# A weight ring of nine blocks instead of ten, with the expert pairs in loops on two engines

**Profiler page.** One profiled execution on the slowest core, in us unless ns is written; L12 is line 12 of the kernel. 1 busy time (PEld: TensorE's weight loads), 2 busy tenths in 40 slices (PEclk: granted clock), 3 DMA queues, 4 the chain that ended last, 5 costly groups with the idle time before them and its releaser, 6 DMA issues.

```text
span 853.6 us, 9625 instructions
## 1 busy us (share of the span) xinstructions
PE 771.8 (90%) x3765; PEld 371.1 (43%) x3765; DVE 233.1 (27%) x531; ACT 151.5 (18%) x389; POOL 63.5 (7%) x126
## 2 busy tenths in 40 slices
PE   3799788999999999887899996999999999996794
PEld 1345554536544444233234544554744344442331
DVE  0004344455201010000335046455701101010046
ACT  0201223213111111011112113223311011110120
POOL 0000001001000011001000030000200001101000
PEclk9699699999999999999999996999999999999998
DMA  8999970269999999999999999621189999999971
GB/s 306 387 321 401 388 265 1 99 259 392 420 419 415 418 420 418 418 421 412 419 389 381 386 400 417 261 99 28 72 324 417 422 417 417 420 418 416 418 319 50
DMA packets 78530, 287.46 MB, mean 337 GB/s; under 512 B 6508, under 2 KB 12140, under 8 KB 62100
## 3 DMA queue, kind: packets, MB, share of 16 engines
q1 hardware_dynamic: 74452, 275.60, 81.5%
q10 hardware_dynamic: 2880, 7.03, 2.1%
q0 software_dynamic: 1152, 4.19, 1.2%
HBM read 278.99 MB, written 7.82 MB: 336 GB/s over the span
## 4 chain that ended last, share of the span: by engine, by line
PE 54%; SPq 25%; DVE 8%; DMA 7%; ACT 2%; issue 2%; POOL 1%; ACTq 0%; DVEq 0%
SPq L580 13%; PE bank L998 12%; PE bank L745 9%; SPq L575 7%; PE bank L834 6%; PE bank L1032 6%; DMA ring<-in_exp_w_up 5%; SPq L576 4%; PE bank L782 3%; PE bank L969 3%; PE bank L672 3%; DMA ring<-in_w_mod 2%; PE bank L651 2%; PE bank L813 2%; PE bank L791 2%
## 5 line engine op out<-in xcount | busy, mean ns | idle before, releaser
L998 PE MATMUL bank<-ring,arena 128*64 128x512 f32 x1024 | 228.5, 600 | 23.1 <-DMA ring<-in_exp_w_up 22.4
L998 PEld LDWEIGHTS bank<-ring,arena 128*64 128x64 f32 x1024 | 75.5, 138 | 172.6 <-issue 154.1
L1032 PE MATMUL bank<-ring,arena 128*64 128x512 f32 x512 | 113.8, 596 | 4.4 <-DMA ring<-in_exp_w_down 3.4
L1538 DVE TENSOR_TENSOR arena<-bank,arena 128x256 f32<-128x256 f32 x32 | 13.6, 424 | 243.6 <-ACT arena L1693 243.6
L745 PE MATMUL bank<-ring,arena 128*128 128x512 f32 (+2 forms) x224 | 73.5, 490 | 0.7 <-ACT arena L1627 0.7
L1032 PEld LDWEIGHTS bank<-ring,arena 128*64 128x64 f32 x512 | 36.2, 137 | 70.2 <-issue 63.2
L969 PE MATMUL bank<-arena 128*128 128x128 f32 x512 | 62.2, 275 | 0.0
L969 PEld LDWEIGHTS bank<-arena 128*128 128x128 f32 x512 | 59.6, 192 | 1.3 <-issue 1.0
L1617 ACT ACTIVATE arena<-bank 128x512 f32<-128x512 f32 (+6 forms) x67 | 37.2, 579 | 121.3 <-PE bank L745 65.0
L672 PE MATMUL bank<-ring,cwin 128*32 128x512 f32 x384 | 47.1, 640 | 12.4 <-DMA ring<-in_w_mod 12.4
L745 PEld LDWEIGHTS bank<-ring,arena 128*128 128x128 f32 x224 | 42.4, 190 | 31.5 <-issue 29.1
(11 more groups left out here) (170 smaller groups left out, 640.5 us busy)
## 6 DMA issues: line engine op xcount, KB each, us to landing
ring<-in_exp_w_gate SPq DMA_DIRECT2D x64, 1024.0 KB, 20.4
ring<-in_exp_w_up SPq DMA_DIRECT2D x64, 1024.0 KB, 20.6
ring<-in_exp_w_down SPq DMA_DIRECT2D x64, 1024.0 KB, 24.1
ring<-in_w_mod SPq DMA_DIRECT2D x24, 2048.0 KB, 19.5
expert_rows<-arena ACTq DMA_DIRECT2D x12, 512.0 KB, 7.9
ring<-in_w_out_ab SPq DMA_DIRECT2D x2, 2048.0 KB, 19.4
ring<-in_w_in_c SPq DMA_DIRECT2D x2, 2048.0 KB, 23.3
ring<-in_w_out_c SPq DMA_DIRECT2D x2, 2048.0 KB, 10.5
```

What stands on the lines that cost most here:

```text
L998: mm = nc.tensor.matmul(pb(key)[SLOTS * hf:SLOTS * (hf + 1), :], xeT[b][:, k * P + SLOTS * a:k * P + SLOTS * (a + 1)], w[:, :, k % 4, hf * ...
L1032: mm = nc.tensor.matmul(pb(key)[SLOTS * a:SLOTS * (a + 1), :], hp[:, c:c + SLOTS], w[:, a, kf % 2, hf * HALF:(hf + 1) * HALF], start=(kf = ...
```

**Old kernel.**

| what | value |
|---|---|
| median of 3 runs (lowest to highest) | 855.37 us (852.08 to 859.71) |
| profiled execution, its own time / its span | 855.37 us / 853.6 us |
| busy share of the span: TensorE, weight load, VectorE, ScalarE, GpSimd | 90%, 43%, 27%, 18%, 7% |
| mean granted TensorE clock | 0.959 |
| DMA moved / mean rate over the span | 287.46 MB / 337 GB/s |
| gate/up matmuls (L998), 128x512 f32 | x1024, 600 ns each, 228.5 us |
| expert weight issue, size and median time to landing | 1024.0 KB, 20.4 us (gate) |

**Task.**

```python
for l in range(2):
    h = modulate(x, shift0, scale0)
    x = layer_norm(ALPHA * x + gate0 * attention[l](h))          # l=0: MLA and windowed GQA, l=1: GQA
    h = modulate(x, shift1, scale1)
    x = layer_norm(ALPHA * x + gate1 * moe(h))

def moe(h):                                                      # 16 experts, 2 per token
    gates = top1_group_top2_experts(sigmoid(h @ router_w))
    hid = silu(einsum("nd,edf->nef", h, w_gate)) * einsum("nd,edf->nef", h, w_up)
    return einsum("nef,efd->nd", hid * gates, w_down)            # w_*: 1024 x 512 per expert
```

**Modification.** The ring has nine slots. Six blocks a pair times three pairs is 18, two turns of nine, so the first six pairs (sync queue) and pairs 1 to 6 (TensorE) are now loops of two passes over three pairs, with waits and addresses computed from the loop's counter. The two buffers of turned attention output (`oT_even`) move from the ring's block of low-rank weights to the arena, whose expert tiles shift; `mhalf` is read at the columns of `rstd`; the program's scratch for DMA descriptors of GpSimd has its default size.

```diff
--- before.py
+++ after.py
@@ -55,7 +55,7 @@
 N_CHUNKS = G * P // SLOTS
 HALF = 512
 BLK = 4096
-RING = 10
+RING = 9
 
 
 C_ID, C_TRI, C_ONE, C_SEL, C_BIAS, C_IOTA, C_PRIO, C_LOW, C_COSA, C_SINA, C_COSB, C_SINB = (
@@ -318,7 +318,7 @@
         rw = sb("rw", KD * N_EXP)[:].rearrange("p (k e) -> p k e", e=N_EXP)
         cvec = sb("cvec", 2 * KD)[:].rearrange("p (g k) -> p g k", g=G)
         cexp = sb("cexp", 2 * KD)[:].rearrange("p (g k) -> p g k", g=G)
-        mhalf = sb("mhalf", 20)
+        mhalf = sb("mhalf", 40)
         ss = sb("ss", 40)
         rstd = sb("rstd", 40)
         bnst = sb("bnst", G * 2 * 6)[:].rearrange("p (g h s) -> p g h s", g=G, h=2)
@@ -349,7 +349,7 @@
         lnT = lnT_flat.rearrange("p (q w t h) -> p t w h q", q=4, w=2, t=2 * DEPTH)
         ab = sb("ab", 64)[:].rearrange("p (s a g k) -> p s a g k", s=2, a=2, g=G)
         sc1 = sb("sc1", 2 * KD)[:].rearrange("p (g k) -> p g k", g=G)
-        arena = sb("arena", 9728)
+        arena = sb("arena", 10176)
 
         bank = [ctx.enter_context(nc.psum_tensor(f"bank{b}", [P, HALF], F32)) for b in range(8)]
         filled = [sem(f"filled{b}") for b in range(8)]
@@ -427,6 +427,7 @@
         kbT = ar(o0 + 2304, 384)
         cache_vb, cache_kb, cache_c = ar(o0 + 2688, 128), ar(o0 + 2816, 128), ar(o0 + 2944, 160)
         qa = ar(o0 + 2816, 384).rearrange("p (h c) -> p h c", h=4)
+        oT_even = [ar(o0 + 3200 + 256 * b, 256) for b in range(2)]
         qa_cos, qa_sin = z[0][:, 0, 0:128], z[0][:, 0, 128:256]
 
         o1 = 4096 + G * C_IN
@@ -442,8 +443,8 @@
         oh = [ar(HALF * b, HALF).rearrange("p (g c) -> p g c", g=G) for b in range(3)]
         xeT = [ar(4096 + D * b, D) for b in range(3)]
         ye_sb = ar(7168, D)
-        e_sb, hid, t_sb = (ar(8192 + 256 * i, 256) for i in range(3))
-        hp = ar(8960, 768)
+        e_sb, hid, t_sb = (ar(8192 + 256 * i, 256) for i in (0, 2, 3))
+        hp = ar(9216, 768)
         oh_ov = xeT[1][:, 0:384].rearrange("p (g c) -> p g c", g=G)
 
         ye_ov = ye_sb[:, HALF:D]
@@ -529,7 +530,6 @@
 
         qTa = [v.rearrange("p (h t) -> p h t", h=4) for v in (ar(1024, HALF), block_ap(lora_n)[:, 2560:3072])]
         va = [ar(1536, HALF), block_ap(lora_n)[:, 3072:3584]]
-        oT_even = [block_ap(lora_n)[:, 3584 + 256 * b:3840 + 256 * b] for b in range(2)]
 
         exp_n = [index[("exp", l, 0)] for l in range(DEPTH)]
         last_n = [index[("exp", l, 3 * N_EXP - 6)] for l in range(DEPTH)]
@@ -581,7 +581,10 @@
                                          w_down[e + a, :, half]).then_inc(got(n + t)[0], 16)
 
             def load_experts(l):
-                for j in range(N_PAIR):
+                with sp.Fori(0, 2) as i:
+                    for j in range(3):
+                        load_pair(l, j, i)
+                for j in range(6, N_PAIR):
                     load_pair(l, j)
 
             def overflow(l):
@@ -1108,8 +1111,9 @@
                     pe.wait_ge(*saved(("mod", 1, 0)))
                     mod_columns(1, 0)
                 pair(l, 0)
-                for j in range(1, N_PAIR - 1):
-                    pair(l, j)
+                with pe.Fori(0, 2) as i:
+                    for j in range(1, 4):
+                        pair(l, j, i)
                 last_pair(l)
 
             def overflow(l):
@@ -1822,7 +1826,7 @@
             def inverse_root(key, c0, c1):
                 n = root(key)
                 pool.wait_ge(s_stat, n)
-                Q.tensor_tensor(rstd[:, c0:c1], ss[:, c0:c1], mhalf[:, 0:c1 - c0], ALU.pow).then_inc(s_rstd, 1)
+                Q.tensor_tensor(rstd[:, c0:c1], ss[:, c0:c1], mhalf[:, c0:c1], ALU.pow).then_inc(s_rstd, 1)
 
             def rope_keys():
 
@@ -1930,7 +1934,7 @@
     import concourse.bacc as _bacc
     from concourse.bass_utils import run_bass_kernel_spmd as _run
 
-    nc = _bacc.Bacc("TRN2", target_bir_lowering=False, num_devices=1, dynamic_dma_scratch_size=2048)
+    nc = _bacc.Bacc("TRN2", target_bir_lowering=False, num_devices=1)
     arrays, ins, outs = {}, {}, {}
     for name in _INS:
         a = np.ascontiguousarray(inputs[name])
```

**After the run.** The kernel now needs 1.4% more time.

| | before | after |
|---|---|---|
| median, lowest to highest of 4 runs each | 854.13 us (852.08 to 859.71) | 865.88 us (863.39 to 871.88) |
| profiled execution, its own time / its span | 855.37 us / 853.6 us | 865.44 us / 863.6 us |
| instructions | 9625 | 9955 |
| mean granted TensorE clock | 0.959 | 0.962 |
| DMA moved / mean rate over the span | 287.46 MB / 337 GB/s | 287.37 MB / 333 GB/s |

The ratio is 1.0137, with a 95% interval from 1.0101 to 1.0173: the changed kernel is slower by 1.4%. The bytes moved and the clock are nearly the same.

The account below looks back on a forecast made before the run. The prediction took the weight stream to bound the expert stages: one 2.10 MB block fewer at each of two standstills, 5.0 us each, +10 us on 855 us, loops at most 1 us either way, gave 865 us, range 857 to 873.

Parts of the forecast that it names:

- The weight stream sets the end of each expert stage: Late in both expert stages: stream at 418 to 419 GB/s, TensorE not full; bytes still to come after attention end the stage.
- One block fewer at each standstill, with the restart at the same point, costs 5.0 us each, 10 us in all: Stream standstills during attention, one per layer: one block, 2.10 MB at 418 GB/s, 5.0 us, twice on the path, +10 us.
- the standstill of layer 0: Layer 0's attention: sync queue waits 40.6 us for a block the output projection holds, while the ring is full.
- The loops cost no more than 1 us: Loops on TensorE and the sync queue: at most 1 us either way.
- a pause at the jump that hides in slack: Loop jumps: where TensorE sets the pace, a pause hides in 5 us of slack a pair (30 us stream, 25 us TensorE).
- The buffers and the scratch touch nothing: Moved buffers and larger scratch: touch no wait in the profile rows cited.
- The way to no loss: TensorE's early pairs or gathered-row stalls set the pace, stream catches up: stays at 855 us; chance within 1%, 0.33.

**Why the prediction was right, and where it was not exact.**

The main cause of the outcome is the lost slot of the weight ring. With nine slots for ten and nothing else changed, the kernel took 865.1 us beside 855.3 us, as much as with the whole change (865.9 us). One block of 2.10 MB fewer is in place when the weight stream stands still during attention; the stream then runs without a break at 418 GB/s until the end of the expert stage, and the stage ends later by about that block's 5.0 us. It happens once in each layer (6.6 and 5.0 us in the profiled executions).

The forecast was 865 us; 865.88 us was measured. Step by step:

- *The weight stream sets the end of each expert stage.* Borne out. With 1.97 MB left out of the loads behind each standstill, the changed kernel fell from 865.9 to 856.5 us; with as much left out of blocks that lay in the ring already, it took 867.5 us.
- *One block fewer at each standstill, with the restart at the same point, costs 5.0 us each, 10 us in all.* In layer 1 it held: from the first gate/up matmul to the end of the last wait for up weights the stage went from 191.30 to 196.34 us, +5.04 us, and the transfers that start in it add up to 79.46 MB for 77.36, 2.10 MB more. In layer 0 the term was too small: the stage went from 196.64 to 203.25 us, +6.6 us, and +6.4 us with the slot taken away and nothing else. There 85.00 MB were moved for 82.20, 2.80 MB more, which is 6.7 us at 418 GB/s. Of these, 2.10 MB are the missing block. Another 0.27 MB were put off at the restart: the block that was missing, a modulation block, must be loaded first, and from the start of the modulation matmuls that let the stream go on to the first gate/up the stream moved less per us. The kernel before, then the kernel after (columns: us; busy us of PE, PEld, DVE, ACT, POOL; PEclk; DMA share; GB/s):

```profile
176.38:219.24 42.86, 41.80 (x278) 23.63 (x279) 20.30 (x59) 10.14 (x21) 5.07 (x13) 0.96 0.95 382
```

```profile
174.83:217.67 42.84, 41.78 (x279) 23.88 (x279) 20.38 (x59) 10.14 (x21) 5.04 (x13) 0.96 0.95 376
```

  6 GB/s over 42.9 us is 0.26 MB, 0.6 us at 418 GB/s. A stretch in which nearly all packets had 2,048 bytes, as those of a modulation block have, ran at 387 GB/s (100 to 120 us of the kernel before); by that rate, as an estimate, the block's 2.10 MB take 0.4 us longer than at 418. The last 0.43 MB, 1.0 us, belong to blocks behind the last one that TensorE waited for: by the end of that wait the loads behind it had come that much further than in the kernel before. Why the awaited block landed that much later beside them stays open. The prediction had no term for either part.
- *Which wait is the standstill of layer 0.* The prediction named the sync queue's wait of 40.6 us for a slot that the output projection held. That wait ends with a single block, loaded at 149 us. The stream restarts for good only behind the next wait, 27.7 us for modulation matmuls, at about 177 us. The name was wrong; the count of blocks was not touched by it, since the slot is missing at either.
- *The loops cost no more than 1 us.* With nine slots, the kernels with and without them took 865.88 and 865.14 us, a difference well inside the spread of either's runs (863.39 to 871.88, 862.9 to 868.6), and in the profiled executions their stages differ by 0.2 us in each layer. The prediction had expected a pause at the jump that hides in slack; at TensorE's two jumps the trace shows no pause to hide (below).
- *The buffers and the scratch touch nothing.* No part of them was run alone. The nine slots alone gave the whole loss, so together they are within the spread of the runs.
- *The way to no loss: the block is given back because the stream catches up.* It did not happen. The stream had no slack to catch up with: its rate late in the stages is 418 to 419 GB/s with ten, nine and eight slots, and already in the first 50 us of layer 0's stage, where TensorE was busy throughout (50.00 of 50.00 us), it was 418 GB/s with ten slots and with nine. A second slot taken away cost 11.0 us more (876.1 us).

The sum of 10 us comes out slightly under the 11.75 us between the medians, and the two stages' 6.6 and 5.0 us add up to 11.65 us. That these two agree to 0.1 us is partly luck, as runs of one kernel spread over some 8 us.

**What to carry to other kernels.**

Where a ring of weights fills up while other work runs, and the stream bounds the stage that follows, price each slot at its bytes over the stream's rate, once for each such standstill: here 2.10 MB at 418 GB/s, 5 us, twice (6.6 and 5.0 us measured). Look for it in the waits of the loading queue, not in busy shares: a queue that waits long with the DMA share at zero, followed by a stage at full rate in which the engine waits for blocks. A slot given up so that loops fit (three pairs of six blocks are two turns of nine) buys loops in place of unrolled code, and in this kernel the loops gave back no time that shows.

**What the runs showed of the hardware that was not expected.**

A loop's jump on TensorE left no gap. In layer 1 of the kernel after, the last pair of the loop's first pass ends with L1035, and the second pass begins with L1001 (start us, us, engine, line, what):

```profile
715.12 7.09 PE L1035 MATMUL bank<-ring,arena 128*64 128x512 f32 x32
722.04 13.47 PE L1001 MATMUL bank<-ring,arena 128*64 128x512 f32 x62
```

The one ends at 722.21 us and the other begins at 722.04 us (the profile models the ends of matmuls), so the matmuls run on across the jump. At the same jump in layer 0 the two times are 317.48 and 317.31 us, and at the same place of layer 1 in the unrolled kernel before they are 717.20 and 717.03 us: 0.17 us of overlap each time. The Trainium skill's page "Runtime: NRT & Kernel Launch", section "Instruction fetch mechanics", states that a taken branch whose target is not in the engine's small window of instructions stalls until it is fetched by DMA. In this trace no such stall reaches TensorE's matmuls at either jump; whether the loop's start still lay in that window is not shown.

The stream also lost its full rate for a while here, at no cost. During layer 1's input projection the sync queue waited 24.6 us for slots that the projection held, with nine blocks, where it had waited 13.3 us with ten (7.0 us for a modulation block and 6.3 us for an output block), and the DMA share in the 44 us of the projection fell from 1.05 to 0.93. Yet the projection's matmuls took 41.30 us in both, and the next expert stage began the same 201.4 us after the end of the first: a standstill followed, and it took the pause in (the sync queue's first long wait behind it, for a slot that the output projection held, was 28.6 us for 32.3 us).
